# Two modulation weight pieces loaded as f32 and copied to bf16 on two engines, with blocks 1 to 3 of x queued behind them

### Which function is being tuned?

```python
for l in range(DEPTH):
    mod = jax.nn.silu(c) @ ada_w[l] + ada_b[l]           # (1024) @ (1024 x 6144)
    sh1, sc1, g1, sh2, sc2, g2 = jnp.split(mod, 6, axis=-1)
    h = modulate(rmsnorm(x, norm1_g[l]), sh1, sc1)       # x is 2048 x 1024
    proj = h @ w_in[l]                                   # (1024 x 2560)
    xr, gr, q, k, v = jnp.split(proj, splits, axis=-1)
    y_rnn = rg_lru_group(xr, gr, ...)
    y_att = chunk_attention_group(q, k, v, rel_bias[l])
    y = jnp.concatenate([y_rnn, y_att], axis=-1) @ w_out[l]
    x = x + g1[:, None, :] * y
    h = modulate(rmsnorm(x, norm2_g[l]), sh2, sc2)
    up = causal_dwconv(h @ w_up[l], ffn_conv_w[l], ffn_conv_b[l])
    ug, uv = jnp.split(up, 2, axis=-1)
    x = x + g2[:, None, :] * ((jax.nn.silu(ug) * uv) @ w_down[l])
return rmsnorm(x, final_g)
```

### What was edited?

Modulation pieces 2 and 3 are loaded in f32 into two buffers in `hy`'s region by the SyncE queue, behind block 0 of x, in halves. ScalarE copies the lower half of each to bf16 and VectorE the upper. GpSimd's queue casts only modulation pieces 0 and 1, then `w_in` piece 0. Blocks 1, 2 and 3 of x stand behind the f32 pieces in SyncE's queue with no wait, and the ten small parameter loads behind those. The statistics and norms of blocks 1, 2 and 3 are moved among the projection tiles on TensorE (after tiles 2, 5 and 9) and VectorE; a few small operations on parameters move later.

```diff
     sq1 = [alloc("sq1_%d" % i, [128, 512], BF16, at=PB + 6144 + 1024 * i) for i in range(8)]
     rstd1 = [alloc("rstd1_%d" % i, [128, 512], F32, at=TMP + 12288 + 2048 * i) for i in range(2)]
     wring = [alloc("wring%d" % i, [128, 8, 512], BF16, at=a) for i, a in enumerate((WR, WR + 8192, WR + 16384, AR, AR + 8192))]
+
+    adaf = [alloc("adaf%d" % i, [128, 8, 512], F32, at=HY + 16384 * i) for i in range(2)]
     pbuf = [alloc("pbuf%d" % i, [128, 2, 512], BF16, at=PB + 2048 * i) for i in range(4)]
     lr = [alloc("lr%d" % i, [128, 512], F32, at=PB + 8192 + 2048 * i) for i in range(2)]
     yt = [alloc("yt%d" % i, [128, 512], F32, at=TMP + 22016 + 2048 * i) for i in range(2)]
...
                 h.dma_start(out=xn[t][:, 4 * k:4 * k + 4, :], in_=x_v[:, 4 * k:4 * k + 4, cols(t)]).then_inc(sem["x%d" % (2 * t + k)], 16)
 
         load_xn(0)
-        load_xn(1)
+
+        for i in range(2):
+            for k in range(2):
+                h.dma_start(out=adaf[i][:, 4 * k:4 * k + 4, :], in_=ada_v[:, 4 * k:4 * k + 4, (2 + i) * 512:(3 + i) * 512]).then_inc(sem["af%d" % (2 * i + k)], 16)
+        for t in range(1, 4):
+            load_xn(t)
         for dst, src in ((p_cw, cw), (p_cb, cb), (p_ba, rba), (p_bx, rbx), (p_lam, rlam),
                          (p_n2g, n2g), (p_nfg, nfg), (p_fcw, fcw), (p_fcb, fcb), (p_far, tfar)):
             h.dma_start(out=dst, in_=src[:, :]).then_inc(sem["prm"], 16)
-
-        e.wait_ge("w3", 16)
-        load_xn(2)
-        load_xn(3)
         e.wait_ge("n1_ha", 8)
         e.wait_ge("n1_hd", 8)
         h.dma_start(out=tn[:], in_=tnear.rearrange("p (h n) -> p h n", n=256)).then_inc(sem["tn"], 16)
...
         def weights(slot, src, i):
             h.dma_start(out=wring[slot][:], in_=src[:, :, i * 512:(i + 1) * 512]).then_inc(sem["w%d" % slot], 16)
 
-        for i in range(4):
+        for i in range(2):
             weights(i, ada_v, i)
         weights(4, win_v, 0)
         e.wait_ge("x7", 16)
...
         def mod_piece(i):
 
             slot = i if i < 4 else 4 if i % 2 == 0 else 0
-            e.wait_ge("w%d" % slot, 16 if i < 4 else 16 * (i // 2) if slot == 4 else 16 * (i // 2 + 1))
+            if i in (2, 3):
+                e.wait_ge("ada_ca", i - 1)
+                e.wait_ge("ada_cd", i - 1)
+            else:
+                e.wait_ge("w%d" % slot, 16 if i < 2 else 16 * (i // 2) if slot == 4 else 16 * (i // 2 + 1))
             e.wait_ge("pre_dve", 2)
             e.wait_ge("mod_dve", i)
             for jj in range(4):
...
                     mm = h.matmul(bank(MODB, 1, i * 4 + jj), wring[slot][:, kc, jj * 128:(jj + 1) * 128], c_bf[:, kc:kc + 1], start=kc == 0, stop=kc == 7)
             mm.then_inc(sem["mod_mm"], 1)
 
-        WIN_AT = ((4, 16), (0, 32), (1, 32), (2, 32), (3, 32))
+        WIN_AT = ((4, 16), (0, 32), (1, 32), (2, 16), (3, 16))
 
         def ip_tile(i):
             p, t, mc = i // 16, i % 16 // 4, i % 4
...
 
         e.wait_ge("init", 1)
         stats1(0)
-        mod_piece(0)
-        stats1(1)
-        for i in range(1, 4):
+        for i in range(4):
             mod_piece(i)
         for i in range(80):
             ip_tile(i)
-            if i == 1:
-                stats1(2)
-            elif i == 4:
-                stats1(3)
+            if i in (2, 5, 9):
+                stats1({2: 1, 5: 2, 9: 3}[i])
             if i in GATE_AT:
                 gates(GATE_AT[i])
             if i in MOD_AT:
...
 
         def gate_tanh(u):
             j = u % 4
+            if u == 0:
+                e.wait_ge("pre_dve", 6)
             if u == 1:
                 e.wait_ge("rg_tap", 24)
             if u >= 2:
...
 
         squares1(0)
         norm1(0)
+        for i in range(2):
+            e.wait_ge("af%d" % (2 * i), 16)
+            h.activation(wring[2 + i][:, 0:4, :], adaf[i][:, 0:4, :], AF.Copy).then_inc(sem["ada_ca"], 1)
+        h1(0)
         squares1(1)
         norm1(1)
-        e.wait_ge("prm", 16 * 10)
-        h.activation(p_cl, p_lam, AF.Exp, scale=-1.0).then_inc(sem["pre_act"], 1)
-        e.wait_ge("pre_act", 2)
-        h.activation(p_cl, p_cl, AF.Ln, bias=1.0).then_inc(sem["pre_act"], 1)
-        h1(0)
         h1(1)
         squares1(2)
         norm1(2)
...
         h1(2)
         norm1(3)
         h1(3)
-        e.wait_ge("pre_dve", 6)
+        e.wait_ge("prm", 16 * 10)
+        h.activation(p_cl, p_lam, AF.Exp, scale=-1.0).then_inc(sem["pre_act"], 1)
+        e.wait_ge("pre_act", 2)
+        h.activation(p_cl, p_cl, AF.Ln, bias=1.0).then_inc(sem["pre_act"], 1)
         e.wait_ge("pad", 4)
         conv(0)
         for i in range(16, 80):
...
         squares1(0)
         norm1(0)
         e.wait_ge("prm0", 32)
-        mod_piece(0)
-        squares1(1)
-        norm1(1)
-        e.wait_ge("prm", 16 * 10)
-        for i in range(1, 4):
+        for i in range(2):
+            mod_piece(i)
+            e.wait_ge("af%d" % (2 * i + 1), 16)
+            h.tensor_copy(wring[2 + i][:, 4:8, :], adaf[i][:, 4:8, :]).then_inc(sem["ada_cd"], 1)
+        for i in range(2, 4):
             mod_piece(i)
         e.wait_ge("mod_dve", 4)
         h.scalar_tensor_tensor(p_gm1, sc1, 1.0, p_n1g, ALU.add, ALU.mult).then_inc(sem["gm1"], 1)
         e.wait_ge("gm1", 1)
         h1(0)
-        h1(1)
-        e.wait_ge("pre_act", 3)
-        h.tensor_scalar(p_cl2, p_cl, -8.0, None, ALU.mult).then_inc(sem["pre_dve"], 1)
-        h.tensor_scalar(p_ba, p_ba, 0.5, None, ALU.mult).then_inc(sem["pre_dve"], 1)
-        h.tensor_scalar(p_bx, p_bx, 0.5, None, ALU.mult).then_inc(sem["pre_dve"], 1)
-        h.tensor_scalar(p_cl, p_cl, -4.0, None, ALU.mult).then_inc(sem["pre_dve"], 1)
         for i in range(80):
+            ip_tile(i)
             if i == 0:
+                squares1(1)
+            elif i == 2:
+                norm1(1)
+                h1(1)
+            elif i == 4:
                 squares1(2)
-            elif i == 2:
+            elif i == 5:
                 norm1(2)
+            elif i == 7:
                 squares1(3)
-            elif i == 7:
+            elif i == 8:
                 norm1(3)
-            ip_tile(i)
+            elif i == 16:
+                e.wait_ge("pre_act", 3)
+                h.tensor_scalar(p_cl2, p_cl, -8.0, None, ALU.mult).then_inc(sem["pre_dve"], 1)
+                h.tensor_scalar(p_ba, p_ba, 0.5, None, ALU.mult).then_inc(sem["pre_dve"], 1)
+                h.tensor_scalar(p_bx, p_bx, 0.5, None, ALU.mult).then_inc(sem["pre_dve"], 1)
+                h.tensor_scalar(p_cl, p_cl, -4.0, None, ALU.mult).then_inc(sem["pre_dve"], 1)
             for u, w in TAP_AT.get(i, []):
                 tap(u, w)
             if 18 <= i < 26:
```

More of the change, by code:

```diff
@@ L105 @@
 SEMS = (["c_in", "prm0", "prm", "init", "wab", "wxb", "idn", "tn"] + ["x%d" % i for i in range(8)] + ["w%d" % i for i in range(5)]
-        + ["pre_act", "pre_dve", "n1_sqa", "n1_sqd", "n1_mm", "n1_ln", "n1_rstd", "n1_xn", "n1_ha", "n1_hd"]
+        + ["pre_act", "pre_dve", "n1_sqa", "n1_sqd", "n1_mm", "n1_ln", "n1_rstd", "n1_xn", "n1_ha", "n1_hd", "af0", "af1", "af2", "af3", "ada_ca", "ada_cd"]
         + ["mod_mm", "mod_dve", "gm1", "gm2", "etab"]
@@ L615, in out_part @@
                 slot = 1 + m // 4
-                e.wait_ge("w%d" % slot, 48)
+                e.wait_ge("w%d" % slot, 48 if slot == 1 else 32)
                 e.wait_ge("at_y", 4 * (t + 1))
```

### What did one profiled run look like?

One profiled execution on the slowest core, in us unless ns is written; L12 is line 12 of the kernel. 1 busy time (PEld: TensorE's weight loads), 2 busy tenths in 40 slices (PEclk: granted clock), 3 DMA queues, 4 the chain that ended last, 5 costly groups with the idle time before them and its releaser, 6 DMA issues.

```text
span 869.1 us, 11893 instructions; the slowest of 8 cores (866.1 to 869.1 us)
## 1 busy us (share of the span) xinstructions
PE 782.4 (90%) x4099; PEld 352.1 (41%) x4099; DVE 522.7 (60%) x616; ACT 427.2 (49%) x519; POOL 254.3 (29%) x193
## 2 busy tenths in 40 slices
PE   0348999999789999699999999999999999999993
PEld 0123444454334444243444444444444444444441
DVE  1538697766544487968777777777777721115233
ACT  1237457777887777457545445454544511112111
POOL 2002003331214354422444453535445250000001
PEclk9999999999999999999999999999999999999997
DMA  8999918977741103469744444444444099004632
GB/s 176 191 238 167 167 20 119 132 106 161 198 45 50 49 2 83 161 132 258 78 43 40 38 37 37 37 38 44 41 38 37 1 105 186 7 1 142 150 97 97
DMA packets 112185, 81.42 MB, mean 94 GB/s; under 512 B 71680, under 2 KB 91520, under 8 KB 112000
## 3 DMA queue, kind: packets, MB, share of 16 engines
q0 software_dynamic: 88608, 37.52, 38.9%
q1 hardware_dynamic: 23520, 43.15, 16.4%
HBM read 101.40 MB, written 16.78 MB: 136 GB/s over the span
## 4 chain that ended last, share of the span: by engine, by line
PE 74%; ACT 7%; issue 6%; DMA 5%; DVE 5%; POOL 2%; another core or an unknown queue 1%; DVEq 0%; ACTq 0%; POOLq 0%
PE psum L687 33%; PE psum L707 15%; PE psum L534 11%; DMA wring<-ada_w 5%; PE psum L623 4%; ACT pbuf L865 3%; PE psum L537 2%; PE psum L609 2%; PE psum L588 2%; PE psum L591 1%; DVE xn L970 1%; PE psum L645 1%; PE psum L516 1%; ACT lr L857 1%; ACT h L881 1%
## 5 line engine op out<-in xcount | busy, mean ns | idle before, releaser
L687 PE MATMUL psum<-h,uring 128*128 128x512 bf16 x1408 | 304.9, 379 | 2.6 <-ACT h L881 1.6
L687 PEld LDWEIGHTS psum<-h,uring 128*128 128x128 bf16 x1408 | 137.4, 98 | 169.7 <-issue 4.7
L707 PE MATMUL psum<-gbuf,wd 128*128 128x512 bf16 x704 | 156.8, 379 | 0.5 <-DVE x2b L1152 0.4
L534 PE MATMUL psum<-hy,wring 128*128 128x512 bf16 x512 | 115.4, 384 | 9.1 <-DMA wring<-w_in 6.9
L457 POOL TENSOR_TENSOR gbuf<-cg,cv 128x1024 bf16<-128x1024 f32 x44 | 103.8, 2361 | 21.2 <-DVE cv L1139 20.6
L707 PEld LDWEIGHTS psum<-gbuf,wd 128*128 128x128 bf16 x704 | 68.7, 98 | 84.0 <-issue 1.4
L914 ACT ACTIVATE cg<-psum,prm 128x1024 f32<-128x1024 f32 x44 | 53.0, 1205 | 91.9 <-PE psum L687 91.9
L1152 DVE SCALAR_TENSOR_TENSOR x2b<-psum,prm,x2b 128x512 f32<-128x512 f32 x32 | 23.7, 750 | 116.1 <-PE psum L707 110.4
L865 ACT ACTIVATE pbuf<-psum 128x1024 bf16<-128x1024 f32 (+3 forms) x112 | 76.8, 703 | 31.0 <-PE psum L591 19.7
L841 ACT ACTIVATE sq<-x2b 128x512 bf16<-128x512 f32 x32 | 20.2, 631 | 134.1 <-DVE x2b L1152 134.0
L447 POOL DMA_DIRECT2D uring<-w_up x44 | 39.7, 904 | 150.1 <-PE psum L687 150.1
(11 more groups left out here) (107 smaller groups left out, 820.8 us busy)
## 6 DMA issues: line engine op xcount, KB each, us to landing
wring<-ada_w POOLq DMA_DIRECT2D x12, 1024.0 KB, 11.7
uring<-w_up POOLq DMA_DIRECT2D x44, 256.0 KB, 5.4
xn<-xT SPq DMA_DIRECT2D x8, 1024.0 KB, 16.6
xb<-xT SPq DMA_DIRECT2D x8, 1024.0 KB, 10.5
x2d<-xb SPq DMA_DIRECT2D x8, 1024.0 KB, 9.7
x2b<-x2d SPq DMA_DIRECT2D x8, 1024.0 KB, 13.1
outT<-x2b SPq DMA_DIRECT2D x32, 256.0 KB, 3.3
wd<-w_down POOLq DMA_DIRECT2D x8, 704.0 KB, 30.7
```

What stands on the lines that cost most here:

```text
L534: mm = h.matmul(bank(i % 3), w[:, kc, mc * 128:(mc + 1) * 128], hy[:, kc, cols(t)], start=kc == 0, stop=kc == 7)
L687: mm = h.matmul(bank(b), uring[n % NU][:, kc, :], h2[:, kc, cols(t)], start=kc == 0, stop=kc == 7)
L707: mm = h.matmul(bank(d % 4), wd[m][:, kc, :], gbuf[kc][:, cols(t)], start=kc == 0, stop=kc == NFC - 1)
```

### How long did it take before?

| what | value |
|---|---|
| median of 3 runs | 871.95 us |
| the profiled execution's own time | 870.87 us |
| its span (slowest core) | 869.1 us |
| TensorE matmul, busy | 782.4 us (90%) |
| VectorE busy | 522.7 us (60%) |
| ScalarE busy | 427.2 us (49%) |
| GpSimd busy | 254.3 us (29%) |
| granted TensorE clock, mean, all cores | 0.985 to 0.988 |
| TensorE busy in 0 to 20, 20 to 40, 40 to 60 us | 1.86, 7.41, 3.87 us |
| TensorE busy in 60 to 80, 80 to 100, 100 to 120 us | 17.66, 18.83, 20.00 us |
| share of the span on the last chain in "DMA wring<-ada_w" | 5% |

### What happened to the run time?

The edit cost 1.5% of the run time.

| | median us | ratio to before, 95% interval |
|---|---|---|
| before | 871.82 (4 runs) | |
| after | 883.94 (4 runs) | 1.0149 [1.0133, 1.0164] |

The change makes the kernel 12.1 us slower. The profiled execution after took 884.15 us, with a span of 882.4 us against 869.1 us.

What follows compares the result with a forecast made beforehand. Bound by transfers up to 58.11 us, then TensorE solidly busy from 85.5 us. First tile 8 us sooner, about 10 us given back in stalls and sums: 871.95 plus 1 us, near 873 us, range 865.5 to 878.

Steps and rivals of the forecast that it cites:

- the half clock after a stall: TensorE left in the slow pace seen at 58.11 us: twelve tiles at half pace add 20 us, 893 us; chance 0.03.
- The first projection tile starts near 50 us, 8 us sooner.: Start of the projection: after the last f32 half, its copies, the fourth piece's matmuls and h of block 0.
- The last f32 half: End of the f32 modulation loads ahead of the first tile: estimated to land near 45 us.
- The f32 path hardly makes a weight piece cheaper: Loads before the first tile: casting 7 us a piece, plain f32 6 us; block 1 of x (6 us) leaves.
- TensorE has one tile of 1.73 us to cover the norm of block 1 and two each for blocks 2 and 3: Among the projection tiles, after each block's sums: too little cover for its norm, stalls of 5.1, 4.5 and 2.8 us.
- What is lost passes to the end: From 85.5 us TensorE is solidly busy, so the balance passes to the end: 871.95 plus 1 us.
- 8 us gained, about 10 us given back, so 1 us in all: Whole kernel: sooner first tile against stalls and extra sums among the tiles, 871.95 plus 1 us, near 873 us.
- the 4 us of gaps before: Among the projection tiles of the kernel before: about 4 us were lost to such gaps.
- one more set of sums: Within the stretch of projection tiles: one more set of sums than before, 1.9 us.
- the landing time: Landing of the last f32 half, which carries the range: some 7 us sooner, 5 us later.

### Why was the prediction wrong?

**The main cause.** The kernel is slower because the norms of blocks 1 to 3 of x were moved in among the projection tiles. With that order alone, and every transfer as before, it took 1.0183 [1.0165, 1.0201] of the time before, 15.5 us more; with the f32 transfers and copies kept, block 1 of x loaded ahead of them and the old order of the work restored it took 1.0003 [0.9976, 1.0030]. TensorE has too few tiles to work on while the chain of squares, sums, root, multiplies and h of the next block runs, and it pays for each gap twice: once by waiting, and once by running at half clock afterwards (granted 0.50 in 70 to 74, 86 to 90 and 98 to 102 us of the profiled core; 1.00 in every 4 us from 50 to 90 us before). Thrown-away matmuls in the gaps kept the clock at 1.00 and brought the changed kernel from 883.9 to 878.6 us.

**The step that failed.** The prediction named the half clock after a stall, priced it for twelve whole tiles (20 us, 893 us in all), gave it a small chance and held it at nothing in its sum. It came about on all eight cores, for part of the tiles only, and cost about 6 us, half of the loss: with the gaps filled by thrown-away matmuls the ratio fell from 1.0149 to 1.0073 on the changed kernel, and from 1.0183 to 1.0118 on the kernel that has the new order alone.

The other steps, point by point:

- *The first projection tile starts near 50 us, 8 us sooner.* The direction was right, the size was off: 51.91 us, 6.2 us sooner, so 1.9 us are missing. The last f32 half landed at 47.70 us and not near 45 us; from there to the first tile it was 4.2 us where 5 us were allowed.
- *The f32 path hardly makes a weight piece cheaper; the gain is that block 1 of x leaves the stretch ahead of the first tile.* Right, and shown: with block 1 loaded ahead of the f32 pieces the first tile starts at 58.47 us, where it was 58.11 us before.
- *TensorE has one tile of 1.73 us to cover the norm of block 1 and two each for blocks 2 and 3, and stalls 5.1, 4.5 and 2.8 us.* The mechanism was right and the term too small. At full clock the stalls, at tiles 4, 8 and 12, are 6.4, 4.6 and 4.0 us, 2.6 us more in total. Nearly all of that is at tiles 4 and 12. The last matmuls of tile 4 wait for h that VectorE makes behind its eight multiplies. Tile 12 waits for its PSUM bank: the copy that frees it stands behind the eight multiplies of block 3 on VectorE, which the prediction did not look at. ScalarE's h of block 3 would have held tile 12 nearly as long, so of its 4.0 us about 0.6 us are the bank's alone, by estimate.
- *What is lost passes to the end.* Right. The first gate's matmuls are 13.15 us later than before and the span 13.3 us longer.
- *8 us gained, about 10 us given back, so 1 us in all.* The sum does not come out of its own terms: 12.4 us of stalls, less the 4 us of gaps before, plus 1.9 us for one more set of sums are 10.3 us, and with 8 us gained that is 2.3 us of loss.

The terms put right: 2.3 us, plus 1.9 us of start, 2.6 us of stalls and about 6 us of clock make about 12.8 us; the measured time grew by 12.1 us and the span of the profiled execution by 13.3 us. The range, 865.5 to 878 us, had room for the landing time alone, and not for the clock.

### What carries over to other kernels?

A start that comes sooner because work was put off is a loan: work out, from the durations in the rows, where the put-off chain will stand and how many tiles cover it, and compare the covers with the chain before counting the gain. Where such a gap on TensorE is partial, with single matmuls at the pace at which another engine makes their input, add the matmuls after it at half clock as a term of the sum: here about 6 us for three gaps. With three PSUM banks in turn, a long block of multiplies on VectorE ahead of the copy that frees a bank turns into a wait on TensorE three tiles later; before counting on its removal, look for what else that tile waits for.

### What did the runs show of the hardware?

- The clock fell without one long idle time. Ahead of and within tile 4 of the kernel after the longest idle times of TensorE were 1.54 and 1.06 us, the others 0.2 to 0.33 us, with most matmuls 0.7 us apart; the granted clock was 0.65 in 66 to 70 us and 0.50 in the 4 us after. In the kernel before, a wait of 2.1 us between stretches that were otherwise fully busy left it at 1.00 on the profiled core, while three others of the eight cores read 0.66 to 0.76 in 70 to 75 us and 1.00 again from 80 us.
- The record of the granted clock and the pace of the matmuls do not always agree. In the kernel before it reads 1.00 from 58 to 62 us, where 10 matmuls of 512 columns fill 3.89 us, about half the pace of the 20 in 4 us from 66 to 70 us. The Trainium skill (TensorE: Matmul & The Clock Gate, "Seeing it yourself") warns that the clock's trace events are unreliable; these stretches agree.
- Two weight pieces as plain f32 with copies, or cast on the way: the kernel took the same time (1.0003 [0.9976, 1.0030]). A plain piece puts 2 MB into SBUF and a cast one 1 MB; the rate of all transfers in 40 to 60 us, x included, was 306 GB/s after and 204 before. The copies of 128x2048 took 1.91 us on ScalarE and 1.23 us on VectorE.
